# Three normalizations of a diffusion block spread over VectorE, ScalarE and GpSimd

### What is the reference?

```python
def _rmsnorm(x, g):
    xf = x.astype(jnp.float32)
    y = xf * lax.rsqrt(jnp.mean(xf * xf, axis=-1, keepdims=True) + NORM_EPS)
    return (y * g.astype(jnp.float32)).astype(x.dtype)

def _modulate(h, shift, scale):
    return h * (1 + scale) + shift
...
h_l = _modulate(_rmsnorm(x, norm_g[i, 0]), mod_l[:, 0], mod_l[:, 1])
h_c = _modulate(_rmsnorm(ctx, norm_g[i, 0]), mod_c[0], mod_c[1])
```

### What does the change do?

For the norms "n01", "n02" and "n11", VectorE multiplies x by the bank over all 512 columns of a chunk, with no gain. ScalarE then computes gain * sq + shift in place in sq, once for each half of 256 columns. GpSimd multiplies the chunk by one and writes it rounded as h_hi. VectorE subtracts h_hi from sq over 512 columns (h_lo), two chunks behind its multiplies. The semaphores count by two per chunk where they counted one per half.

```diff
--- before.py
+++ after.py
@@ -350,6 +350,8 @@
 
             return norm_sem[step], norm_base[key][step] + n
 
+        s_full = sem("norm_full")
+        FULL_BASE = {"n01": 0, "n02": 2 * KC, "n11": 4 * KC}
         s_wide = sem("root_widened")
         s_pj = sem("proj0_done")
         s_pje = sem("proj0_evacuated")
@@ -570,6 +572,14 @@
             pool.wait_ge(s_ones, 1)
 
 
+            def norm_hi(key):
+
+                for kc in range(KC):
+                    pool.wait_ge(s_full, FULL_BASE[key] + 2 * kc + 2)
+                    pool.tensor_tensor(h_hi[:, kc, :], sq[:, kc, :], ones[:, 0:1].to_broadcast([P, T]), ALU.mult)\
+                        .then_inc(norm_sem["hi"], 2)
+
+            norm_hi("n01")
             with pool.Fori(0, H // 2) as i:
                 for u in range(6):
                     pool.wait_ge(m["rsum"], i * 6 + (u + 1))
@@ -603,8 +613,10 @@
                     for f in range(nf):
                         hidden(q, e * 11, f, f0 + f, nt)
 
+            norm_hi("n02")
             with pool.Fori(0, 2) as e:
                 ffn(ff, e, T)
+            norm_hi("n11")
 
 
             for u in range(G_UNITS):
@@ -657,6 +669,14 @@
             def widen(key, bank):
                 act.wait_ge(*normed(key, "spread", 1))
                 act.copy(rstd[:, :], bank[:, :]).then_inc(s_wide, 1)
+
+            def fulls(key, gains, shift):
+
+                for kc in range(KC):
+                    act.wait_ge(*normed(key, "tmp", 2 * kc + 2))
+                    for v in range(2):
+                        act.activation(sq[:, kc, HALVES[v]], sq[:, kc, HALVES[v]], ACT.Identity, bias=shift(kc, v),
+                                       scale=gains(kc, v)).then_inc(s_full, 1)
 
             def highs(key, chunks, nt, shift, home, dst_hi, parts):
 
@@ -684,7 +704,7 @@
             for n in range(ADA_FIRST):
                 ada_first_rows(n)
             split(BASE_PROJ0, KC * PROJ0_COLS[0])
-            highs("n01", KC, T, norms_of(0, 0)[1], 0, h_hi, 2)
+            fulls("n01", lambda kc, v: gain[0][:, 0, kc, v:v + 1], norms_of(0, 0)[1])
             for k in (1, 2):
                 split(BASE_PROJ0 + k, KC * PROJ0_COLS[k])
             act.wait_ge(s_const, 16 * 10)
@@ -872,14 +892,14 @@
                              {0: (BASE_WO0 + 3, KC * WO_COLS_0[3]), 3: (BASE_FFN0, item_size(ITEMS[0])),
                               4: (BASE_FFN0 + 1, item_size(ITEMS[1]))})
             root("n02", KC, D, T, B[7])
-            highs("n02", KC, T, norms_of(0, 1)[1], 0, h_hi, 2)
+            fulls("n02", lambda kc, v: gain[0][:, 1, kc, v:v + 1], norms_of(0, 1)[1])
             act.wait_ge(*normed("n02", "lo", 2 * KC))
             ffn(ff, 2, BASE_FFN0, T, [(BASE_KV1, 2048), (BASE_KV1 + 1, 2048)])
 
 
             squares_after_ffn(KC - 2, KC)
             root("n11", KC, D, T, B[7])
-            highs("n11", KC, T, norms_of(1, 0)[1], 0, h_hi, 2)
+            fulls("n11", lambda kc, v: gain[1][:, 0, kc, v:v + 1], norms_of(1, 0)[1])
 
             def g_exp(u):
                 act.wait_ge(g["nmax"], u + 1)
@@ -1105,6 +1125,22 @@
                 if dst_hi is not None:
                     low(chunks - 1)
 
+            def norm_whole(key, bank):
+
+                dve.wait_ge(*normed(key, "spread", 1))
+
+                def low(kc):
+                    dve.wait_ge(*normed(key, "hi", 2 * kc + 2))
+                    dve.tensor_tensor(h_lo[:, kc, :], sq[:, kc, :], h_hi[:, kc, :].bitcast(f32), ALU.subtract)\
+                       .then_inc(norm_sem["lo"], 2)
+
+                for kc in range(KC):
+                    dve.tensor_tensor(sq[:, kc, :], x_t[:, kc, :], bank[:, :], ALU.mult).then_inc(norm_sem["tmp"], 2)
+                    if kc >= 2:
+                        low(kc - 2)
+                low(KC - 2)
+                low(KC - 1)
+
             def mod_cols(layer, a, b, bias, done):
 
                 for v in range(2):
@@ -1142,8 +1178,7 @@
             gains(0, 0)
             dve.wait_ge(s_mod, 4)
             ga = [[gain[l][:, w] for w in range(2)] for l in range(2)]
-            norm("n01", KC, T, lambda kc, cs: x_t[:, kc, cs], B[6], lambda kc, v: ga[0][0][:, kc, v:v + 1],
-                 norms_of(0, 0)[1], 0, h_hi, h_lo, 2)
+            norm_whole("n01", B[6])
             for k, cols in enumerate(PROJ0_COLS):
                 lo_of((BASE_PROJ0 + k) % SLOTS, KC * cols, BASE_PROJ0 + k + 1)
             dve.wait_ge(s_cr, 3)
@@ -1327,15 +1362,13 @@
 
             wo_phase(0, BASE_WO0, WO_COLS_0, 2, 2, [item_size(ITEMS[s]) for s in range(2)])
             root("n02", T)
-            norm("n02", KC, T, lambda kc, cs: x_t[:, kc, cs], B[7], lambda kc, v: ga[0][1][:, kc, v:v + 1],
-                 norms_of(0, 1)[1], 0, h_hi, h_lo, 2)
+            norm_whole("n02", B[7])
             ffn(ff, 0, 2, BASE_FFN0, T, 2, [(BASE_KV1, 2048), (BASE_KV1 + 1, 2048)])
 
 
             dve.wait_ge(ff["added"], ONE + 32)
             root("n11", T)
-            norm("n11", KC, T, lambda kc, cs: x_t[:, kc, cs], B[7], lambda kc, v: ga[1][0][:, kc, v:v + 1],
-                 norms_of(1, 0)[1], 0, h_hi, h_lo, 2)
+            norm_whole("n11", B[7])
             def k_rope():
                 dve.wait_ge(s_krot1, 1)
                 dve.tensor_tensor(kf_rot[:, :, :], B[4][:, :].rearrange("p (c t) -> p c t", c=2), cs_gqa[:, 1],
```

### Where does the old version spend its time?

One profiled execution on the slowest core, in us unless ns is written; L12 is line 12 of the kernel. 1 busy time (PEld: TensorE's weight loads), 2 busy tenths in 40 slices (PEclk: granted clock), 3 DMA queues, 4 the chain that ended last, 5 costly groups with the idle time before them and its releaser, 6 DMA issues.

```text
span 1524.7 us, 21733 instructions
## 1 busy us (share of the span) xinstructions
PE 1377.8 (90%) x8011; PEld 1129.0 (74%) x8012; DVE 785.3 (52%) x1135; ACT 682.4 (45%) x1008; POOL 172.7 (11%) x145
## 2 busy tenths in 40 slices
PE   5979898797999999999888867889999999999887
PEld 2756666475888888888664435888998998898886
DVE  1555555245233343333634433347887887886443
ACT  3355656424121122122444433447676676666332
POOL 0012223101312213031012220000000000000000
PEclk9989999898999999999898887679999999999998
DMA  9314434642332342313124335139888889888340
GB/s 366 139 44 141 157 128 139 194 111 56 102 92 80 89 125 80 105 58 101 56 81 141 111 111 189 74 127 314 308 313 320 315 305 317 315 309 307 113 152 30
DMA packets 119669, 251.99 MB, mean 165 GB/s; under 512 B 7968, under 2 KB 81952, under 8 KB 118560
## 3 DMA queue, kind: packets, MB, share of 16 engines
q1 hardware_dynamic: 119584, 250.81, 48.4%
HBM read 249.74 MB, written 1.05 MB: 164 GB/s over the span
## 4 chain that ended last, share of the span: by engine, by line
PE 76%; DVE 10%; DMA 6%; issue 4%; ACT 4%; SPq 0%; POOL 0%; ACTq 0%; DVEq 0%; POOLq 0%
PE bank L1572 72%; DMA m_raw<-in_moe 4%; DVE m_lo L1428 3%; ACT m_hi L968 1%; PE bank L1711 1%; DMA first_w<-in_ada 1%; DVE nmax L1159 1%; PE bank L1929 1%; DVE sq L1101 1%; DVE mraw L1356 1%; DMA raw<-in_mla_w_dkv 1%; DMA ada_raw<-in_ada 1%; PE bank L2003 1%; DVE h_lo L1094 1%; PE bank L2072 0%
## 5 line engine op out<-in xcount | busy, mean ns | idle before, releaser
L1428 DVE TENSOR_TENSOR m_lo<-m_raw,m_hi 128x1536 fp32r<-128x1536 f32 (+1 forms) x192 | 309.8, 1620 | 112.2 <-ACT m_hi L968 110.9
L968 ACT CAST m_hi<-m_raw 128x1536 fp32r<-128x1536 f32 (+1 forms) x192 | 263.3, 1374 | 148.1 <-DMA m_raw<-in_moe 83.1
L1572 PE MATMUL bank<-h_hi,w_hi 128*128 128x512 f32 (+1 forms) x544 | 214.0, 393 | 11.7 <-DVE h_lo L1094 11.7
L1572 PE MATMUL bank<-h_lo,w_hi 128*128 128x512 f32 (+1 forms) x544 | 210.7, 387 | 0.0
L1572 PE MATMUL bank<-h_hi,w_lo 128*128 128x512 f32 (+2 forms) x544 | 205.6, 385 | 0.0
L1572 PE MATMUL bank<-m_hi,xg_hi 128*128 128x384 f32 (+1 forms) x448 | 149.3, 333 | 2.5 <-issue 2.3
L1572 PE MATMUL bank<-m_lo,xg_hi 128*128 128x384 f32 (+1 forms) x448 | 146.5, 327 | 0.0
L1572 PE MATMUL bank<-m_hi,xg_lo 128*128 128x384 f32 (+1 forms) x448 | 146.3, 326 | 0.0
L1075 DVE TENSOR_TENSOR w_lo<-raw,w_hi 128x2048 fp32r<-128x2048 f32 (+4 forms) x49 | 112.5, 2302 | 52.8 <-ACT w_hi L845 33.4
L1572 PEld LDWEIGHTS bank<-h_hi,w_hi 128*128 128x128 f32 x544 | 103.8, 191 | 40.4 <-issue 13.8
L1572 PEld LDWEIGHTS bank<-h_lo,w_hi 128*128 128x128 f32 x544 | 103.8, 191 | 22.3 <-issue 0.8
(11 more groups left out here) (256 smaller groups left out, 2623.6 us busy)
## 6 DMA issues: line engine op xcount, KB each, us to landing
m_raw<-in_moe SPq DMA_DIRECT2D x144, 768.0 KB, 5.7
ada_raw<-in_ada SPq DMA_DIRECT2D x80, 512.0 KB, 4.6
m_raw<-in_moe SPq DMA_DIRECT2D x48, 512.0 KB, 3.6
raw<-in_ffn_w_gate_up SPq DMA_DIRECT2D x44, 512.0 KB, 4.9
first_w<-in_ada SPq DMA_DIRECT2D x8, 1024.0 KB, 16.2
mw_raw<-in_mla SPq DMA_DIRECT2D x8, 640.0 KB, 6.4
raw<-in_ffn_w_down SPq DMA_DIRECT2D x8, 576.0 KB, 4.6
raw<-in_ffn_w_down SPq DMA_DIRECT2D x12, 384.0 KB, 3.4
```

The costliest lines, as they stand in the source:

```text
L968: act.copy(m_hi[:, slot, 0:size], m_raw[:, slot, 0:size]).then_inc(mo["w_hi"], 1)
L1428: dve.tensor_tensor(m_lo[:, slot, 0:cut], m_raw[:, slot, 0:cut], m_hi[:, slot, 0:cut].bitcast(f32), ALU.subtract).then_inc(mo["w_lo"], 1)
L1572: return pe.matmul(out_, lhs, rhs, start=start, stop=stop, skip_group_check=True)
```

### How long did it take before?

| what | value |
|---|---|
| time, median of 3 runs | 1529.94 us (1521.8 to 1538.88) |
| the profiled execution: time, span | 1526.51 us, 1524.7 us |
| TensorE matmuls busy | 1377.8 us (90% of the span) |
| VectorE busy | 785.3 us (52%) |
| ScalarE busy | 682.4 us (45%) |
| GpSimd busy | 172.7 us (11%) |
| granted TensorE clock, mean | 0.938 of full speed |
| TensorE's idle time put down to h_lo (L1094), by norm | 4.6, 4.5 and 2.6 us |

### Faster or slower?

The kernel needs nearly the same time, 0.35% more.

The kernel after takes 1533.76 us (median of 20 runs, 1527.18 to 1540.23), the kernel before 1528.99 us (median of 20, 1520.84 to 1538.88). The ratio is 1.0035, with a 95% interval from 1.0019 to 1.0051: by this ratio slower by 5.4 us, between 2.9 and 7.8 (the two medians stand 4.8 us apart).

What follows compares the result with a forecast made beforehand. VectorE's pace was taken to bound the second norm, the first chunk's delay the other two. Losses of 1.1 us (third), 1.1 to 1.4 (first) and about zero (second) gave 2 to 3 us slower: 1532 us, between 1523 and 1544.

Steps and rivals of the forecast that it cites:

- the sum: Over the three norms: third loses 1.1 us, first about as much or 1.4, second about zero; in all 2 to 3 slower.
- TensorE waits only for the first chunk in norms 1 and 3: Norms at 37.40 and 741.79: TensorE then runs 32.63 and 28.23 us without a wait; a faster pace behind buys nothing.
- the first chunk comes 1.1 us later: Start of each norm: first chunk's lows done after 3.5 to 3.6 us instead of 2.45; 1.1 later, perhaps 1.4 in norm 1.
- neither GpSimd nor ScalarE becomes the pace: Per chunk in the norms: GpSimd 1.04 us, ScalarE two halves of 0.50, against VectorE's 1.3 to 1.4.
- the second norm comes out at about zero: Norm at 356, ahead of the feed-forward: loses 1.1 us at its start, gains 0.2 on each of seven chunks, 1.4.
- The slow tail: GpSimd and VectorE hold each other up: 2.5 us and more per chunk, 8 us per norm, 1554 us; 7% for over 1% slower.

### Why was the prediction right in direction and low in size?

Each of the 18 subtractions that met an h_hi, of 24, ended 0.55 us behind GpSimd's end. With a multiply of the same size in the subtraction's place, one of whose inputs was the PSUM bank, and the same waits and order (h_lo then has wrong values), the kernel took 1527.52 us (0.9989 of before, interval 0.9970 to 1.0009); with that input in SBUF again 1533.23 us (1.0025, 1.0000 to 1.0051); the change itself 1533.76 us (1.0035, 1.0019 to 1.0051). In two more kernels ScalarE wrote h_hi in GpSimd's place: with GpSimd idle the subtraction took 0.69 us, and with GpSimd multiplying into a tile that nobody reads it took 0.86 us. From the first VectorE multiply of each norm, in us, as the traces show it:

| kernel | mean h_lo | norm 1: first product | norm 2: last subtraction ends | norm 3: first product |
|---|---|---|---|---|
| before | two of 0.477 | 3.69 | 12.68 | 2.59 |
| after | 1.071 | 6.07 | 15.19 | 4.69 |
| one input in PSUM | 0.688 | 5.30 | 12.40 | 3.94 |
| the same edit, input in SBUF | 1.070 | 5.87 | 15.19 | 4.69 |
| ScalarE writes h_hi, GpSimd idle | 0.692 | 4.33 | 15.22 | 3.46 |
| ScalarE writes h_hi, GpSimd multiplies for nobody | 0.858 | 5.04 | 15.39 | 3.63 |

In norm 1 the figure also holds the chain's wait for ScalarE, which is splitting weights when the norm begins; in the run with GpSimd idle that split happened to begin 0.43 us ahead of the first multiply, in the kernel after 0.05 us behind it, so ScalarE was free 1.59 and 2.07 us after the first multiply.

After less before is 2.38 + 2.51 + 2.10 = 7.0 us; the interval of the measured loss is 2.9 to 7.8. Of it, after less the run with one input in PSUM is 0.77 + 2.79 + 0.75 = 4.3 us: the collisions. The rest, 1.61 - 0.28 + 1.35 = 2.7 us, is the longer chain and the wider instructions.

These are delays inside the norms, and not all of them reach the end. From the first multiply of one norm to that of the next, in us (the fourth norm is one that the change leaves alone; one profile each):

| kernel | norm 1 to 2 | norm 2 to 3 | norm 3 to 4 |
|---|---|---|---|
| before | 322.75 | 382.74 | 226.66 |
| after | 327.01 | 385.32 | 228.15 |
| one input in PSUM | 323.91 | 382.50 | 226.43 |
| the same edit, input in SBUF | 324.72 | 385.41 | 228.35 |
| ScalarE writes h_hi, GpSimd idle | 322.02 | 385.57 | 226.41 |
| ScalarE writes h_hi, GpSimd multiplies for nobody | 326.67 | 385.45 | 226.07 |

The 2.51 us of the second norm arrive in full, as 2.58 (of the 3.45 us at its first silu, 0.9 are taken up again). Of the 2.10 us of the third, 1.49 are left at the fourth norm, and of its 1.35 us with one input in PSUM nothing is left: what follows takes that up. Behind the first norm the kernel after lost more than its 2.38 us. There, in the trace after, TensorE's granted clock was 0.50 from 88 to 98 us, as with GpSimd multiplying for nobody, against 0.97 before and 0.94 with the same edit and the input in SBUF; whether the change brings this on is open, so the 4.26 us more between the first two norms are not all shown to be its doing. To the fourth norm the kernel with one input in PSUM lost 0.7 us in all and the one with that input in SBUF 6.3, which goes the same way as the times. Behind the fourth norm, where no edit touches anything, the six profiles lie between 555.0 and 563.9 us, so two single times that stand a few us apart show nothing.

By the 2.7 us of the rest alone the kernel would lose 0.18%, while the run without collisions was 0.11% faster, with an interval up to 0.09% slower. The third norm's part that does not arrive fills some of this gap. Its clock also rose earlier (3.1 and 2.7 us behind the first product of norms 2 and 3, against 4.7 and 4.0 before); how much that gives was not measured.

The forecast was 2 to 3 us slower (1532 us, from 1523 to 1544), "below the scatter of the runs". The time came inside the range, but more by the range's width than by the sum: the sum leaves out the collisions, and for the kernel that it describes, the one without them, the measured time was 1.7 us below before (from 4.6 below to 1.4 above) and not 2 to 3 above. The collisions were missing from the sum, and the delays were taken to reach the end in full; that these two errors go against each other is luck. Step by step:

- That TensorE waits only for the first chunk in norms 1 and 3 and then runs through: right. In the trace after, its waits for h_lo there are one of 7.0 us and one of 4.8 us, each ahead of its first product, and none later. A slower pace is not free in norm 1, though: VectorE splits weights behind its last subtraction, and with ScalarE setting a pace of 1.70 us per chunk TensorE waited 0.8 us for that split.
- That the first chunk comes 1.1 us later (1.1 to 1.4 in norm 1), its h_lo done 3.5 to 3.6 us after the norm's first multiply: the direction was right, the size about half of what came, 2.10 us in norm 3 and 2.38 in norm 1. In norm 3 h_lo was done after 4.55 us (746.17 to 750.72). Two terms were short: the subtraction, put at 0.69 and measured at 1.45 because GpSimd was at the next chunk, and ScalarE's two halves, put at 0.91 to 1.0 and measured at 1.10, since the form with a gain takes 0.591 us where the one without took 0.499.
- That neither GpSimd nor ScalarE becomes the pace, since 1.04 and 1.0 us per chunk are below VectorE's 1.3 to 1.4: this step failed. It compared the engines as if each worked by itself. 0.55 us of the subtraction always lay behind GpSimd's 1.04, so by an estimate the two together take 1.59 us of each chunk, or 1.45 where the next h_hi begins 0.14 us ahead of the subtraction's end, as the trace shows; measured were 1.45 and 2.01 us in turn, 1.73 on average. Every second multiply stood behind a subtraction of 1.49 us, and its chunk came late to ScalarE and so to GpSimd, which idled 0.97 us for it. With one input in PSUM the chunks of norm 2 followed each other by 1.2 to 1.3 us.
- That the second norm comes out at about zero, 1.1 lost and 1.4 won over seven chunks: it lost 2.5 us. Without the collisions it ended 0.28 us earlier than before, so "about zero" was right for the kernel that the forecast had in mind. The forecast took 368.50 us for the time at which TensorE takes the last chunk before. It is the seventh; the last subtraction ended at 369.14, since the last pair has no multiply between, so there are six full steps to win on and not seven.
- The slow tail, in which the two engines hold each other up, was named but priced at 2.5 us and more per chunk and 8 us per norm, and left at 7%. The mechanism was the one that came, at 1.73 us per chunk and 0.8 to 2.8 us per norm.

The Trainium skill has the rule, on the page SBUF — State Buffer, section "Who interferes with whom": a VectorE instruction with two SBUF inputs contends with a GpSimd instruction that reads SBUF, the ports that they share are an exclusive lock, the order of issue decides which one blocks, and outside the 2-port performance modes a VectorE instruction with at most one SBUF input does not contend. The traces agree: where the two met, 0.54 to 0.55 us of the subtraction lay behind GpSimd's end, and the multiply (0.68 us) and the h_lo with a PSUM input (0.69 us) never stretched.

The Trainium skill, page ScalarE: Activation LUTs, section "What ACT_TABLE_LOAD costs", says that each operand given as a pointer adds about 93 ns to an ACTIVATE. The traces agree: 499 ns with the shift alone, 591 ns with shift and gain.

### What carries over to other kernels?

Before moving work to GpSimd beside VectorE, sort VectorE's instructions of that stretch by what they read. Those with two SBUF inputs have to be added to the time of a GpSimd instruction that reads SBUF, not set beside it; those with an input in PSUM ran free (0.69 us against 1.07 here). And where TensorE is fast enough once it runs, as behind two of these norms, count the time to the first chunk and not the pace: every engine put into the chain costs its whole instruction once. Then look at what follows the norm, as a delay of 1 us may be taken up there (1.35 us behind the third norm was).

### What did the runs show of the hardware?

Behind the second norm TensorE's granted clock rose to its upper level 3.1 us after the first product with the collisions away, 4.7 us before, 6.8 us with ScalarE setting the pace at 1.70 us, but only 12.3 and 12.7 us after it in the two kernels whose chunks came 1.45 and 2.01 us apart in turn. In these two the first silu came 0.9 and 1.0 us later than the delay of the last subtraction explains: at the lower level the products start 0.43 us apart, at the upper one 0.23. The pace alone does not set the length. With GpSimd multiplying for nobody, the chunks came 1.70 us apart as well, and the clock rose 3.9 us after the first product and not 6.8. One profile of each kernel shows this, so the lengths are single readings.

The hold-up works both ways. In the kernel after and in the one with the same edit but the input in SBUF, the longest h_hi took 1.49 us instead of 1.04, and the first three of the third norm together 3.48 us where they took 3.04 us with one input of VectorE's instruction in PSUM.
